# Page numbers read ahead, inputs in pieces and paired head sums in a hybrid decoder step

**Trace summary.** How to read it: one execution, slowest core, us unless ns; L and a number is a source line. 1 busy time by engine, 2 the same in 40 slices (tenths; PEclk the granted TensorE clock), 3 DMA queues, 4 the chain that set the end, 5 groups by cost and what they waited for, 6 DMA issues and landing times.

```text
span 2301.1 us, 37244 instructions
## 1 busy us (share of the span) xinstructions
PE 2094.6 (91%) x12814; PEld 1717.5 (75%) x12816; DVE 1557.9 (68%) x3186; ACT 895.8 (39%) x1455; POOL 1041.9 (45%) x968
## 2 busy tenths in 40 slices
PE   5987877888678699899999999999999999999997
PEld 3534543355545499899999999888888888888886
DVE  1333782576122468988889835788888888888886
ACT  2114553211432333455556544334433334343333
POOL 1001023442200122077777427778777777763331
PEclk9998778989877699999999999999999999999999
DMA  5000002555730342488888876799999999999983
GB/s 206 9 9 21 1 27 72 161 170 162 258 153 1 127 141 83 135 239 215 228 240 234 250 231 219 264 352 335 343 354 342 330 329 332 331 334 334 332 311 126
DMA packets 241128, 479.95 MB, mean 209 GB/s; under 512 B 49361, under 2 KB 141906, under 8 KB 239698
## 3 DMA queue, kind: packets, MB, share of 16 engines
q1 hardware_dynamic: 162674, 314.60, 40.6%
q0 software_dynamic: 71680, 144.69, 19.2%
q10 hardware_dynamic: 6624, 18.88, 2.3%
HBM read 436.26 MB, written 41.80 MB: 208 GB/s over the span
## 4 chain that ended last, share of the span: by engine, by line
PE 52%; POOL 5%; DVE 5%; issue 2%; DMA 2%; ACT 1%; POOLq 0%; ACTq 0%; DVEq 0%
PE psC L2344 27%; PE psC L2361 18%; PE psB L1824 5%; POOL aS L2041 4%; PE psC L2332 1%; DVE Ul L2170 1%; POOL ring L2033 1%; DMA rU<-in_peer_uT 1%; PE psB L1812 1%; DVE gi L1474 1%; ACT Uh L2084 0%; DMA ring<-in_peer_v,idxV 0%; DVE ohC L2186 0%; DVE gv L1471 0%; DMA acts<-stage 0%
## 5 line engine op out<-in xcount | busy, mean ns | idle before, releaser
L2344 PE MATMUL psC<-xh,Uh 128*128 128x256 f32 (+1 forms) x2048 | 612.5, 299 | 17.6 <-DVE Ul L2170 13.3
L2344 PE MATMUL psC<-xl,Uh 128*128 128x256 f32 (+1 forms) x2048 | 606.3, 296 | 0.0
L2344 PE MATMUL psC<-xh,Ul 128*128 128x256 f32 (+1 forms) x2048 | 605.8, 296 | 0.0
L2344 PEld LDWEIGHTS psC<-xh,Uh 128*128 128x128 f32 x2048 | 387.6, 189 | 31.7 <-DVE Ul L2170 11.1
L2033 POOL DMA_INDIRECT ring<-in_peer_v,idxV x256 | 308.4, 1205 | 185.4 <-DVE h L2227 126.5
L2344 PEld LDWEIGHTS psC<-xh,Ul 128*128 128x128 f32 x2048 | 388.1, 190 | 5.4
L2344 PEld LDWEIGHTS psC<-xl,Uh 128*128 128x128 f32 x2048 | 387.6, 189 | 0.0
L2170 DVE TENSOR_TENSOR Ul<-rU,Uh 128x1024 fp32r<-128x1024 f32 x252 | 307.2, 1220 | 95.8 <-ACT Uh L2084 94.4
L2041 POOL DMA_INDIRECT aS<-acts,idxA x256 | 296.8, 1159 | 135.7 <-issue 77.4
L2227 DVE SCALAR_TENSOR_TENSOR h<-ring,wS,h 128x1024 f32<-128x1024 f32 x256 | 325.7, 1280 | 16.4 <-DMA ring<-in_peer_v,idxV 16.1
L2025 POOL DMA_INDIRECT gates<-gD,idxG x128 | 246.6, 1927 | 143.5 <-DVE idxG L2198 66.9
(11 more groups left out here) (313 smaller groups left out, 2997.5 us busy)
## 6 DMA issues: line engine op xcount, KB each, us to landing
rU<-in_peer_uT SPq DMA_DIRECT2D x256, 512.0 KB
rV<-in_peer_v SPq DMA_DIRECT2D x128, 512.0 KB, 5.3
gr<-gates SPq DMA_DIRECT2D x32, 640.0 KB, 7.5
arena<-in_poolM SPq DMA_DIRECT2D x128, 128.0 KB, 2.1
acts<-stage SPq DMA_DIRECT2D x32, 512.0 KB, 5.2
gates<-gst ACTq DMA_DIRECT2D x6, 2048.0 KB, 8.9
wraw<-in_w_pq SPq DMA_DIRECT2D x16, 512.0 KB, 3.6
gates<-zeros SPq DMA_DIRECT2D x4, 2048.0 KB, 9.6
```

The costliest lines, as they stand in the source:

```text
L2344: last = M(bank(b + k, hi - lo), a[:, at, c], x[:, d, lo:hi], start=(d == 0 and a is Uh and x is xh), stop=(d == KD - 1 and x is xl))
```

**Old kernel.**

| what | value |
|---|---|
| time, median of 3 | 2301.8 us (2300.34 to 2301.85) |
| profiled execution | 2302.72 us, span 2301.1 us |
| TensorE busy | 2094.6 us (91%) |
| VectorE, ScalarE, GpSimd busy | 1557.9, 895.8, 1041.9 us |
| first matmul of the input projection | 32.58 us from the span's start |
| indexer on TensorE | 385.56 to about 423 us |
| the 8 pair steps on TensorE | 425.97 to about 640 us |
| first matmul of the PEER mixer's expert loop | 972.55 us |

**Computes.**

```python
h += W_o [ MLA head group | DSA head group ](RMSNorm(h))   # one input projection W_in
h += MemoryCrossAttn(RMSNorm(h), mem)
h += PEER(RMSNorm(h))                                       # 16,384 single-neuron experts
y = RMSNorm_final(h)
...
dots = jnp.einsum('bthd,bsd->bths', iqb, ik)                # DSA indexer, ik: paged keys
score = jnp.einsum('bth,bths->bts', iwb, jax.nn.relu(dots))
_, idx = lax.top_k(jnp.where(causal[None], score, -jnp.inf), topk)
```

**Change tried.**

- Page numbers are read into registers in a batch ahead of the semaphore wait: up to 36 for index keys and rotated keys, all of a pair step's for the pages. The DMA starts follow the wait.
- DSA pages are started by SyncE and GpSimd, 16 each; ScalarE starts none.
- x has one semaphore for each block and is loaded first; W_in is loaded in four column pieces of all rows, each with its semaphore. Two blocks are transposed ahead of the first projection, three after it. Squares get a tile of their own.
- The indexer's head sums go to two column halves of TensorE (output partitions 0 to 63 and 64 to 127), with four ReLU buffers, and are issued in groups. The copy of the scores for the top-k then is one instruction on 128 partitions.

```diff
         sel = sb("selS", [P, 8])
-        relus = region(31304, 2, 512)
+        relus = region(25288, 4, 512)
         selE = region(20480, NB, 8, NQ, p=NS)
...
-        SP_PAGES = [x for n, x in enumerate(PAGES) if n % 8 in (0, 1, 2)]
-        POOL_PAGES = [x for n, x in enumerate(PAGES) if n % 8 in (3, 4, 5)]
-        ACT_PAGES = [x for n, x in enumerate(PAGES) if n % 8 in (6, 7)]
-        AFTER = {2: 4, 4: 7}
+        SP_PAGES, POOL_PAGES = PAGES[0::2], PAGES[1::2]
         def landed(i, first, cached, keyed):
             return 16 * sum(len(cached if SMP[j][0] == 0 else keyed)
                             for j in range(first, i + 1) if PLACE[j] == PLACE[i])
-        def load_page(eng, dst, pool, b, j, done):
-            pg = eng.value_load(pts[0:1, b * NPAGE + j:b * NPAGE + j + 1], min_val=0, max_val=T["n_pool"] - 1)
+        def page_number(eng, b, j):
+            return eng.value_load(pts[0:1, b * NPAGE + j:b * NPAGE + j + 1], min_val=0, max_val=T["n_pool"] - 1)
+        def load_page(eng, dst, pool, pg, done):
             eng.dma_start(dst, T[pool][bass.ds(pg, 1), :, :].rearrange("a q c -> (a q) c")).then_inc(done, 16)
+        AHEAD = 36
         def load_index_keys(eng, j0, j1, done):
+            order = [(b, j) for b in range(NB) for j in range(j0, j1)]
+            early = 2 * (j1 - j0)
+            def load(pg, b, j):
+                p, b2 = divmod(b, 2)
+                load_page(eng, ikT[64 * b2:64 * b2 + 64, p, j * PAGE:(j + 1) * PAGE], "ikT", pg, done)
             eng.wait_ge(S["ql_ev"], 1)
-            for b in range(NB):
-                if b == 2:
-                    eng.wait_ge(S["at_oe"], N_MLA)
-                p, b2 = divmod(b, 2)
-                for j in range(j0, j1):
-                    load_page(eng, ikT[64 * b2:64 * b2 + 64, p, j * PAGE:(j + 1) * PAGE], "ikT", b, j, done)
+            for b, j in order[:early]:
+                load(page_number(eng, b, j), b, j)
+            numbers = [page_number(eng, b, j) for b, j in order[early:early + AHEAD]]
+            eng.wait_ge(S["at_oe"], N_MLA)
+            for n, (b, j) in enumerate(order[early:]):
+                load(numbers[n] if n < AHEAD else page_number(eng, b, j), b, j)
+        def load_rotated_keys(pool):
+            order = [(b, j) for b in range(NB) for j in range(NPAGE)]
+            numbers = [page_number(pool, b, j) for b, j in order[:AHEAD]]
+            pool.wait_ge(S["at_oe"], n_self)
+            pool.wait_ge(S["out_st"], 16 * 4 * NBLK)
+            for n, (b, j) in enumerate(order):
+                g = 32 * (b % 4)
+                load_page(pool, krT[g:g + 32, b // 4, j * PAGE:(j + 1) * PAGE], "krT",
+                          numbers[n] if n < AHEAD else page_number(pool, b, j), kr_in[b // 2])
         def load_kv(eng, i, pages, done):
             kind, p = SMP[i]
+            numbers = [page_number(eng, 2 * p + b2, j) for b2, j in pages]
             if i == 0:
                 eng.wait_ge(S["at_oe"], n_self)
...
-                load_page(eng, KV[PLACE[i]][b2][:, j, :], ("poolM", "poolD")[kind], 2 * p + b2, j,
+                load_page(eng, KV[PLACE[i]][b2][:, j, :], ("poolM", "poolD")[kind], numbers[n],
                           done[PLACE[i]])
...
             for t in range(4):
-                sp.dma_start(h[:, t, :], T["x_prompt"][0, t * P:(t + 1) * P, :]).then_inc(S["x_in"], 16)
-            sp.dma_start(h[0:NS, 4, :], T["x_sample"].rearrange("b t d -> (b t) d")).then_inc(S["x_in"], 16)
-            sp.dma_start(gcol[:], T["gcol"]).then_inc(S["gk_in"], 16)
-            sp.dma_start(gkv[:], T["mla_kv_norm"].broadcast_to([P, P])).then_inc(S["gk_in"], 16)
-            for k in range(KD):
-                sp.dma_start(win[:, k, :], T["w_in"][:, k, :]).then_inc(S["win_in"], 16)
+                sp.dma_start(h[:, t, :], T["x_prompt"][0, t * P:(t + 1) * P, :]).then_inc(x_in[t], 16)
+                if t == 0:
+                    sp.dma_start(cst[:, 0:C_CAUSAL], T["cst"][:, 0:C_CAUSAL]).then_inc(S["id_in"], 16)
+                    sp.dma_start(gcol[:], T["gcol"]).then_inc(S["gk_in"], 16)
+            sp.dma_start(h[0:NS, 4, :], T["x_sample"].rearrange("b t d -> (b t) d")).then_inc(x_in[4], 16)
+            for c in range(4):
+                w = slice(c * PC, (c + 1) * PC)
+                sp.dma_start(win[:, :, w], T["w_in"][:, :, w]).then_inc(win_in[c], 16)
+                if c == 0:
+                    sp.dma_start(cst[:, C_CAUSAL:], T["cst"][:, C_CAUSAL:]).then_inc(S["cst_in"], 16)
+            sp.dma_start(gkv[:], T["mla_kv_norm"].broadcast_to([P, P])).then_inc(S["gkv_in"], 16)
             sp.dma_start(pts[:], T["page_table"]).then_inc(S["pt_in"], 16)
...
                     if stage == "mix":
-                        act.wait_ge(S["x_in"], 16 * NBLK)
-                    elif stage == "mem":
+                        act.wait_ge(x_in[t], 16)
+                        nc.scalar.activation(squares[0:R, t, :], src_of(stage, t), ACT.Square,
+                                             accum_out=st[0:R, u:u + 1]).then_inc(S["sq_done"], 1)
+                        return
+                    if stage == "mem":
                         act.wait_ge(S["mem_in"], 16)
...
                     act.wait_ge(S["rstd_done"], u + 1)
+                    if stage == "mix" and u >= 2:
+                        act.wait_ge(S["tp_done"], 2 * (u - 1))
                     nc.scalar.activation(xs_of(stage)[0:R, u % 2, :], src_of(stage, t), ACT.Copy,
...
-                n = 512 if i % 5 < 4 else NS
+                n = 512 if KC[i % 5] < 4 else NS
                 act.wait_ge(S["xi_mm"], i + 1)
-                if i >= 2:
-                    act.wait_ge(S["xi_sc"], i - 1)
-                nc.scalar.activation(relus[:, i % 2, 0:n], bank(5 + i % 2, n), ACT.Relu)\
+                if i >= 4:
+                    act.wait_ge(S["xi_sc"], i - 3)
+                nc.scalar.activation(relus[:, i % 4, 0:n], bank(3 + i % 4, n), ACT.Relu)\
                     .then_inc(S["xi_relu"], 1)
-            act.wait_ge(S["pt_in"], 16)
...
                     pr = P if c < 4 else NS
                     nc.scalar.activation(PTs[0:pr, k % 2, 0:n], bank(turn_bank(i, k), n, p1=pr), ACT.Copy)\
                         .then_inc(S["ss_PT"], 1)
-                    if c >= 1 and i in (2, 4):
-                        load_kv(act, AFTER[i], [x for x in ACT_PAGES if x[1] // 4 == c - 1], kv_act)
-                if i == 3:
-                    load_kv(act, 5, ACT_PAGES, kv_act)
-                    load_kv(act, 6, ACT_PAGES, kv_act)
                 if i == 1:
                     act.wait_ge(S["wo_mm"], 4)
                     load_w_half(act, 1)
...
             dve.wait_ge(S["xi_sc"], 20)
-            V.tensor_copy(sw[0:NS, 0:PART], PS[0:NS, 0:PART])
             V.memset(sw[0:NS, PART:WIDE], TAKEN)
-            V.tensor_copy(sw[NS:P, 0:PAST - PART], PS[0:NS, PART:PAST]).then_inc(S["sw_done"], 1)
-            V.tensor_tensor(sw[NS:P, PAST - PART:WIDE], PS[0:NS, PAST:NEWC], cst[0:NS, C_NEW:C_NEW + NS], ALU.add)\
+            V.tensor_copy(sw[:, 0:PART], PS[:, 0:PART]).then_inc(S["sw_done"], 1)
+            V.tensor_tensor(sw[NS:P, PART:WIDE], bank(2, NS, p1=NS), cst[0:NS, C_NEW:C_NEW + NS], ALU.add)\
                 .then_inc(S["sw_done"], 1)
             dve.wait_ge(S["sw_done"], 2)
...
-            pe.wait_ge(S["cst_in"], 16)
-            norm_transpose("mix")
-            pe.wait_ge(S["win_in"], 16 * KD)
+            pe.wait_ge(S["id_in"], 16)
             def project(t):
                 R = rows(t)
                 pe.wait_ge(S["xT_done"], 2 * (t + 1))
                 for c in range(4):
+                    if t == 0:
+                        pe.wait_ge(win_in[c], 16)
                     if t >= 1:
                         pe.wait_ge(S["pj_act"] if c < 2 else S["pj_dve"], 2 * (t - 1) + c % 2 + 1)
                     for k in range(KD):
...
+            norm_transpose("mix", 0, 2)
             for t in range(NBLK + 1):
+                if t == 1:
+                    norm_transpose("mix", 2)
                 if t < NBLK:
                     project(t)
                 if t >= 1:
...
             def head_sum(i):
-                p, kc = divmod(i, 5)
+                p, kc = i // 5, KC[i % 5]
                 n = 512 if kc < 4 else NS
+                part = kc // 2 if kc < 4 else 0
                 pe.wait_ge(S["xi_relu"], i + 1)
-                M(bank(kc, n, p1=NS), Dp[:, p, :], relus[:, i % 2, 0:n], start=(p == 0), stop=(p == 3),
-                  skip_group_check=True).then_inc(S["xi_sc"], 1)
+                M(bank(kc % 2 if kc < 4 else 2, n, p0=NS * part, p1=NS * part + NS), Dp[:, p, :],
+                  relus[:, i % 4, 0:n], start=(p == 0), stop=(p == 3), skip_group_check=True)\
+                    .then_inc(S["xi_sc"], 1)
             pe.wait_ge(ik_sp, 16 * NB * IK_SP)
             pe.wait_ge(ik_pool, 16 * NB * (NPAGE - IK_SP))
+            summed = 0
             for i in range(20):
-                p, kc = divmod(i, 5)
```

(49 more changed lines are left out.)

**After the run.** The edit saved 1.4% of the run time.

| | before | after |
|---|---|---|
| time, median | 2301.82 us (2300.34 to 2301.91) | 2269.8 us (2262.45 to 2273.11) |
| profiled execution | 2302.72 us, span 2301.1 us | 2273.11 us, span 2271.4 us |
| second block's projection ends (the next transposes start) | 81.64 us | 72.85 us |
| indexer starts on TensorE | 385.56 us | 367.94 us |
| pair 0, first scores | 425.97 us | 394.64 us |

The kernel became faster by 32 us, or 1.4%: the ratio is 0.9862, 95% interval 0.9845 to 0.9879.

A forecast was written before the change was run, and what follows sets the result against it. The prediction took TensorE's waits for page loads and ScalarE's exponentials to bound the first 640 us. It summed 10 + 9 + 8 + 8 + 1.5 + 10 = 46.5 us gained, giving 2255 us, range 2238 to 2277.

The forecast's parts named there:

- the earlier start: First projections: with x loaded first and three of five blocks transposed after the first projection, 10 us gained.
- the hiding of pair 0's reads: Self-attention and indexer: page numbers read ahead of the wait, so pair 0's 32 pages start during the indexer.
- the 17.5 us for the indexer and the DSA steps: Indexer and DSA steps: 8 us from head sums, 1.5 us from the single copy, 8 us from DSA waits.
- 10 + 9 us for keys and pages: Index keys and MLA pages: the 10.2 us key wait goes, and 9 us of page waits are gained.
- The index keys would end early: Ahead of the indexer: with 36 reads ahead of the wait, keys end before self-attention; 10.2 us go.
- Of the 15.2 us of waits for MLA pages 9 would be gained: MLA pair steps: SyncE's lead melts, 6 us of the 15.2 us stay as waits, 9 us gained.
- Paired head sums: Indexer: alternating column halves handle twice the columns in the same time; eight pairs save 8 us.
- the single copy of the scores: Indexer's end: one copy of the scores saves 1.5 us.
- ScalarE, free of page starts: DSA steps: pair 5's pages still wait for the mask and move 4.2 MB; 8 of 14.0 us gained.
- W_in's pieces: Projection at the start: pieces of W_in arrive about as fast as they are used; no separate size given.
- The strongest way to slower: Projection: pauses for W_in pieces keep TensorE's clock down, its 121 us up to double, 2376 us; slower had chance 0.02.
- VectorE's top-k: MLA steps: nearly busy throughout, more likely just eats some gain than makes the kernel slower; no size given.

**Why the direction and range held and the sum did not.**

The main cause: the pair steps of sample attention are paced by the engines that start the page loads, above all by SyncE, which starts all MLA pages one after the other. With the change its last MLA page starts 29 us earlier; without any register read for the pages of the pair steps (places fixed, so other pages' data) the changed kernel took 2248.8 instead of 2269.8 us. Two things moved the queue. x and W_in in pieces alone, in the kernel before, took 2290.4 us against 2301.73 us: 11 us. Reading the page numbers of a pair step in a batch ahead of the wait is worth 19 us: with each number read at its own start, all else as changed, the kernel took 2288.81 instead of 2269.8 us. The two make 30 of the 32 us. What the other parts add without that batch (keys read ahead, paired head sums, DSA pages on two engines) is the step from 2290.4 to 2288.81 us, within the noise.

The prediction was 2255 us, a gain of 46.5 us, within 2238 to 2277 us. It added up what each part would save on TensorE. Of its mechanism, the earlier start and the hiding of pair 0's reads held; the 17.5 us for the indexer and the DSA steps did not come. That its 10 + 9 us for keys and pages come near the measured 19 us is luck in part, since neither term came about in the place where it was put. Point by point:

- The index keys would end early, and TensorE's 10.2 us of waiting for them go: the wait went, but not the time. With the keys read ahead and the pair pages not, TensorE waited 11.1 us for the pages of pair 0 instead. Shortening one queue's wait helps only if the next thing in that queue comes earlier too.
- Of the 15.2 us of waits for MLA pages 9 would be gained: the term had the wrong sign, and the waits rose to 20.0 us. The prediction saw that SyncE still needs about 36 us for a pair (20 reading, 16 starting) against TensorE's 31, so that its lead melts, but not that the shorter indexer takes this lead away at once: TensorE came to pair 0 while its last pages were still landing (2.1 us of waiting), whereas with the old indexer it came 11 us later and waited for no MLA page at all. A batch hides reads only where SyncE would wait anyway, which was so ahead of pair 0. Between the pages of pair 0 and pair 1 the trace shows 18 us with 32 register reads and no start, from 395.8 us on, though the indexer products for which these starts wait had ended at 391.4 us.
- Paired head sums would bring 8 us, the single copy of the scores 1.5: TensorE did get that far ahead. Taken back alone, with the old indexer in the changed kernel, they cost nothing: 2268.49 us. Pair 0 began 11.2 us later and pair 2 0.7 us earlier, since SyncE's starts came within 1.3 us of the same times. These 9.5 us of the sum were off the critical path.
- ScalarE, free of page starts, would bring 8 of 14.0 us in the DSA steps: the 14.0 us wait went, and waits for pages of 10.4, 5.4 and 5.2 us took its place; the DSA steps became 3.5 us longer. The 14.0 us, ahead of the second DSA pair, had hidden a wait for pages nearly as long: in the kernel before, GpSimd's last start for that pair ended at 577.3 us, so that with the median 4.0 us to landing its page was there at about 581 us (an estimate), while ScalarE's exponential, the releaser, ended at 582.2 us. What the DSA steps lost, they lost at their last pair, which began 19.2 us behind the third instead of 14.5, and behind it (3.4 us). Two engines start 16 pages each where three started 12, 12 and 8, and each first reads its 16 numbers. GpSimd's stretches show it, each preceded by its reads (timeline of the changed kernel):

```profile
554.25 9.34 POOL L227 DMA_DIRECT2D arena<-in_poolD  x16 [9.63 <-issue]
572.63 9.33 POOL L227 DMA_DIRECT2D arena<-in_poolD  x16 [9.05 <-issue]
```

  That is 18.4 us from one pair to the next, and TensorE's pairs come every 18.5 and 19.2 us. Before, an engine with 12 pages at 1.15 us needed 13.8 us. No run has the batch with three engines; without any reads the DSA steps took 70.3 instead of 81.2 us.
- 10 us at the start: right, 8.8 us in the profiled run of the changed kernel and 10.4 us with this part alone. The projection itself began 14.1 us earlier (18.52 us); three transposes behind it cost 3.9 us of that.
- W_in's pieces would arrive about as fast as they are used: right but for the first piece, 4.2 us of waiting. The strongest way to slower, 2376 us, was a granted clock that stays down through the projection. It did not stay down: it was 0.50 of full speed from the start at 18.5 us to 24 us and 1.00 behind that, and the first projection took 26.78 us, the next ones 24.0.
- VectorE's top-k would more likely just eat some gain: it does, once the pages are no limit. With fixed places of the pages the MLA steps shortened by 9.4 us and not by the 20.0 us of waits: VectorE came to the reductions of pairs 1 and 2 straight from the top-k, without idle time in front of them.

The Trainium skill ("DMA: Bandwidth & Descriptors", "Issuing engines are not separate DMA queues") says that starting DMAs on several engines saves only the sequencer's time to start them, usually small beside the transfer. Here it was not small: 1.09 us a page before the change, for 128 KB, beside 2.1 us from start to landing by the median, and taking the register reads out of the changed kernel gained 21 us. The Trainium skill ("TensorEngine Tiling (Array Packing)", "When to Use Tiling") gives two-fold column tiling for at most 64 columns of weights; the trace agrees (four records of 512 columns in 1.08 us, two in 1.07 us before), and the end time did not move with it.

Open: behind the pair steps the span before has 1659.3 us, and the five later traces 1653.1 to 1656.2 us, though nothing is changed there. Up to the first matmul of the mixer's expert loop (926.5 us before, 901.5 us after; 972.55 us, given ahead of the prediction, is a later stretch of that loop) both traces take 284.7 us, so the 4.7 us lie in the loop. No run separates this further; single times of one kernel lie up to 14 us apart.

**What to carry to other kernels.**

Treat an engine that starts transfers as a resource with its own time for each start: add up its reads and starts for one step and compare that with the step's compute. Work moved ahead of a wait is hidden only if the engine really waits there; if it comes late to the semaphore, the same work delays the first transfer instead. Before saving time on the compute engine ahead of such a queue, see when the queue delivers: what is saved turns into a wait.

**What the runs showed of the hardware.**

A read of a page number takes 0.27 us as an instruction, but SyncE gets through one only every 0.56 us even when 32 stand in a row; a start behind ready registers takes 0.54 us. So reading in a batch made reads no cheaper.

A wait also costs behind its end. Busy times of TensorE, its weight loads, VectorE, ScalarE and GpSimd, then the granted clock, the DMA share and GB/s of the changed kernel, at the end of TensorE's wait ahead of pair 1 (424.25 to 433.34 us), in the scores behind it, and after them:

```profile
429.00:433.00 4.00, 0.00 (x0) 0.00 (x0) 3.90 (x5) 0.00 (x0) 0.99 (x2) 0.50 0.72 218
433.00:438.00 5.00, 4.66 (x52) 4.67 (x54) 2.81 (x5) 0.00 (x0) 1.98 (x4) 0.58 0.08 16
438.00:443.00 5.00, 5.00 (x34) 2.95 (x30) 0.00 (x0) 0.00 (x0) 2.42 (x5) 1.00 0.07 16
```

In the last 4 us of 9.1 us of idling the granted clock was at its lower level (0.50, or 1.2 GHz). It stayed there for most of the scores (0.58 on average) and was at 2.4 GHz again from 438 us on. The 68 score records took 5.70 us instead of the 3.83 us that they take in pairs without a wait: 1.9 us more.
